# Weighing each stick-breaking tile one slot later on GpSimd: tile c+4 in slot c instead of tile c+5

### What is the reference?

```python
def stick_breaking(q, k, v, q_pos, k_pos):
    z = jnp.einsum('bqhd,bkhd->bhqk', q, k).astype(jnp.float32) * (HEAD_DIM ** -0.5)
    mask = k_pos[None, :] < q_pos[:, None]
    log_keep = jnp.where(mask, jax.nn.log_sigmoid(-z), 0.0)
    after = lax.cumsum(log_keep, axis=3, reverse=True) - log_keep
    w = jnp.where(mask, jnp.exp(jax.nn.log_sigmoid(z) + after), 0.0)
    return jnp.einsum('bhqk,bkhd->bqhd', w.astype(v.dtype), v)
```

### What does the change do?

In slot c GpSimd weighs tile c+4 where it weighed tile c+5. The tiles, their number and all waits stay; what moves is the place of each weighing against the other two things that GpSimd does in the same slots, the gating product `gate_o` and the low part of a weight chunk, `split_lo`. Tile c+5, which stood ahead of these in slot c, now stands behind them in slot c+1.

```diff
             for c in range(SLOT_0, SLOTS_ALL):
                 sample.gpsimd(pool, c)
-                if 0 <= c + 5 < SB_SLOTS:
-                    weigh(c + 5)
+                if 0 <= c + 4 < SB_SLOTS:
+                    weigh(c + 4)
                 for n in m_steps(c, M_MULT):
                     gate_o(n)
                 for j in splits(c):
                     flow.split_lo(pool, j)
```

### Where does the old version spend its time?

How to read it: one execution, slowest core, us unless ns; L and a number is a source line. 1 busy time by engine, 2 the same in 40 slices (tenths; PEclk the granted TensorE clock), 3 DMA queues, 4 the chain that set the end, 5 groups by cost and what they waited for, 6 DMA issues and landing times.

```text
span 1475.8 us, 23501 instructions
## 1 busy us (share of the span) xinstructions
PE 1374.2 (93%) x7794; PEld 1168.6 (79%) x7794; DVE 1028.8 (70%) x1467; ACT 892.5 (60%) x1927; POOL 582.1 (39%) x481
## 2 busy tenths in 40 slices
PE   3999887999989999879999999999999999999988
PEld 3887775888878878768977999888888777878867
DVE  4666664677667666552578777888888888888931
ACT  5653333555545445432667777877777788888831
POOL 2120000210201101032657655686556676666742
PEclk9999998999999999989999999999999999999999
DMA  7126556555635555385788875666675655445633
GB/s 274 38 93 223 209 207 184 156 149 145 177 115 162 147 147 153 125 245 163 200 230 238 242 228 161 197 198 182 203 208 157 180 178 150 133 133 153 188 117 107
DMA packets 267534, 254.37 MB, mean 172 GB/s; under 512 B 22448, under 2 KB 198184, under 8 KB 266648
## 3 DMA queue, kind: packets, MB, share of 16 engines
q1 hardware_dynamic: 267416, 252.88, 57.6%
HBM read 165.84 MB, written 87.16 MB: 171 GB/s over the span
## 4 chain that ended last, share of the span: by engine, by line
PE 40%; issue 6%; POOL 4%; DVE 3%; ACT 2%; DMA 2%; SPq 1%; POOLq 0%; DVEq 0%; ACTq 0%
PE c_flow L2102 6%; PE c_turn L2069 6%; PE c_flow L2104 6%; PE c_flow L2103 6%; PE c_score L2057 3%; PE c_o L2083 3%; PE c_score L2058 3%; PE c_o L2082 3%; POOL c_weight L1881 3%; DMA c_o_in<-oT 1%; POOL f_w_lo L1385 1%; ACT cache_k_rows L1910 1%; POOL c_o_in L1888 1%; PE c_flow L2117 1%; DVE f_kept L1990 1%
## 5 line engine op out<-in xcount | busy, mean ns | idle before, releaser
L1881 POOL TENSOR_TENSOR c_weight<-cache_k_rows,f_kept 128x512 f32<-128x512 f32 (+2 forms) x320 | 304.8, 980 | 75.5 <-PE c_turn L2069 61.9
L1990 DVE TENSOR_TENSOR_SCAN f_kept<-f_keep,f_kept,c_score 128x513 f32<-128x513 f32 x192 | 245.2, 1277 | 35.1 <-ACT cache_k_rows L1910 28.9
L1385 POOL TENSOR_TENSOR f_w_lo<-f_w_raw,f_w_hi 128x1024 fp32r<-128x1024 f32 x64 | 155.1, 2424 | 244.2 <-ACT f_w_hi L1381 244.2
L1918 ACT ACTIVATE c_w_hi<-c_turn 128x512 fp32r<-128x512 f32 (+1 forms) x320 | 171.7, 537 | 90.2 <-PE c_turn L2069 86.9
L1998 DVE TENSOR_TENSOR c_w_lo<-c_turn,c_w_hi 128x512 fp32r<-128x512 f32 (+1 forms) x320 | 191.2, 597 | 49.2 <-ACT c_w_hi L1918 45.6
L1910 ACT ACTIVATE cache_k_rows<-c_score 128x512 f32<-128x512 f32 (+2 forms) x320 | 174.0, 544 | 36.8 <-POOL c_weight L1881 36.7
L2069 PE MATMUL c_turn<-ident,c_weight 128*128 128x128 f32 x1088 | 172.6, 274 | 9.3 <-POOL c_weight L1881 6.8
L1907 ACT ACTIVATE f_keep<-c_score 128x512 f32<-128x512 f32 (+2 forms) x320 | 171.6, 536 | 14.7 <-PE c_score L2060 7.7
L76 POOL TENSOR_TENSOR w_w_lo<-w_w_raw,w_w_hi 128x1024 fp32r<-128x1024 f32 x18 | 43.3, 2408 | 345.1 <-ACT w_w_hi L71 345.1
L104 PE MATMUL b_ps<-XH,w_w_hi 128*128 128x512 f32 (+1 forms) x480 | 178.8, 373 | 0.0
L106 PE MATMUL b_ps<-XH,w_w_lo 128*128 128x512 f32 (+1 forms) x480 | 169.9, 354 | 0.0
(11 more groups left out here) (238 smaller groups left out, 3134.7 us busy)
## 6 DMA issues: line engine op xcount, KB each, us to landing
f_k<-k_parts SPq DMA_DIRECT2D x80, 256.0 KB, 4.0
f_v<-v_parts SPq DMA_DIRECT2D x80, 256.0 KB, 2.8
f_w_raw<-in_w_in SPq DMA_DIRECT2D x32, 512.0 KB, 4.8
f_q<-q_parts SPq DMA_DIRECT2D x64, 256.0 KB, 5.4
f_w_raw<-in_w_out SPq DMA_DIRECT2D x32, 512.0 KB, 4.1
w_w_raw<-in_w_in SPq DMA_DIRECT2D x18, 512.0 KB, 4.7
k_parts<-b_part SPq DMA_DIRECT2D x16, 512.0 KB, 3.1
v_parts<-b_vpart SPq DMA_DIRECT2D x16, 512.0 KB, 3.5
```

What stands on the lines that cost most here:

```text
L1881: pool.tensor_tensor(weight[:, u.number % 2, j, 0:n], take[:, j, 0:n], kept[:, j, 1:n + 1], ALU.mult).then_inc(weighted, 1)
L1918: act.activation(w_hi[n][:, cols], turn_ps[c % 2][:, cols], ACT.Copy).then_inc(hi_ready, 1)
L1990: dve.tensor_tensor_scan(kept[:, j, down], keep[:, c % 2, down], score[c % 2][:, 0:1].to_broadcast([P, n]), above, ALU.mult, ALU.bypass).t ...
```

### How fast was the old version?

| what | before |
|---|---|
| device time, median of 3 | 1478.21 us (1476.59 to 1478.79) |
| profiled execution, own time / span | 1477.97 us / 1475.8 us |
| TensorE matmul busy, whole span | 1374.2 us (93%) |
| VectorE / ScalarE / GpSimd busy | 1028.8 / 892.5 / 582.1 us |
| from 1050 to 1200 us (150 us of the sweep) | TensorE 144.72, VectorE 125.28, ScalarE 116.72, GpSimd 95.11 us busy |
| first and last weighing | 701.4 and 1408.8 us |
| TensorE's idle time that ended with a weighing | 11.5 us before weight loads, 6.8 us before matmuls |

### What was expected?

The prediction took TensorE to bound the sweep, so its added waits lengthen the time: about 50 splits at a mean of 0.8 us, 40 us, come to 1518 us. It predicted 1516 us, range 1490 to 1545 us.

### What happened to the run time?

The edit cost 6.6% of the run time.

| what | before | after |
|---|---|---|
| device time, median | 1478.79 us (1476.59 to 1482.5, 5 runs) | 1577.01 us (1571.48 to 1581.25, 5 runs) |
| ratio, 95% interval | | 1.0661 (1.064 to 1.0682) |
| profiled execution, span | 1475.8 us | 1569.3 us |
| TensorE matmul busy | 1374.2 us (93%) | 1398.1 us (89%) |
| GpSimd busy | 582.1 us | 578.4 us |

The kernel became 98 us slower. The work is the same 23501 instructions; GpSimd alone has another order.

What follows compares the result with a forecast made beforehand.

Steps and rivals of the forecast that it cites:

- the chain: Behind a GpSimd weight split: late weighing, sigmoid 2.7 us later, its scan late, TensorE's scores waiting 1.2 us.
- 0.8 us for each split: Mean TensorE loss over about 50 splits in the sweep, allowing for looser meetings and replaced waits: 40 us.
- the 1.2 us of the one window: At the split of slot c shown: TensorE's scores of tile c+11 wait 1.2 us for the late scan.
- the first turn of a unit: TensorE's turn needing all four weighings: loses in the same way when the split falls just ahead; no size given.
- the way to the other side: Slots between ScalarE and TensorE swallow most delays, unit turn frees the split: about 1473 us; chance 0.06 faster, 0.10 within 0.2%.

### Why was the prediction wrong in size and right in kind?

**The main cause.** GpSimd runs its program in order, and about 50 times in the sweep it stands idle at the low part of a weight chunk until ScalarE has made the high part; the change puts one weighing more behind that wait (a weighing is the product that makes the weights of one tile). With only the weight splits ahead of a weighing, and the gating products put back, the kernel took 1572.21 us against 1480.33 us: the splits alone make 91.9 us of the 98 us. In the split that was followed through the trace, a tile whose scan had ended at 1044.02 us was weighed at 1052.58 us: GpSimd idled 6.39 us and split for 2.37 us with that tile ready.

**Right: that it would be slower, and the chain.** It was forecast that behind a split the sigmoid that reuses the late tile's buffer would start 2.7 us late, the scan behind it too, and TensorE would wait before the scores that need the scan. In the changed kernel ScalarE idled 2.55 us before that sigmoid. With this chain alone (the sigmoid made to wait for one weighing more, GpSimd's order as before) the kernel took 1565.86 us against 1477.3 us, and all of its growth lies three slots behind a split, where the chain ends.

**Wrong: 0.8 us for each split.** The step that failed is the mean. The forecast worked out 1.2 us from one split, took off a third because not each split would meet TensorE so closely, and came with 50 splits to 40 us. The runs gave 91.9 / 50 = 1.8 us for each split with the splits alone behind the change, and 1.7 us with the chain alone. No row had shown the slack that was taken off. There was little waiting to replace: TensorE's matmuls waited for a scan 11 times before, 7.3 us in total. And no kind of split was free of the cost: of the 49 that could be followed in the changed kernel, the 18 in the third slot of a unit of four tiles cost 3.0 us each, the other 31 cost 1.5 us each. With the chain alone TensorE waited 51.9 us for a scan and 12.8 us for a sigmoid before the scores, about 1.3 us for each of 50 splits, close to the 1.2 us of the one window; most of the other 0.4 us is longer records at half clock (17 us in sum, told below). So the reduction was not borne out, and the 1.2 us lacked what follows a wait.

**Wrong: the first turn of a unit, named and not priced.** A turn is TensorE's transpose of a tile's weights, and the first of a unit needs all four weighings. The forecast said that these turns lose in the same way when the split falls just ahead, and gave them no term. The program's slot numbers put 18 of the about 50 splits in the third slot of a unit, where the next turn needs the tile that moves behind the split. The very split from which the forecast was worked out was one of them: TensorE waited 2.40 us at that turn, and not at all at the scores for which 1.2 us were forecast. In all it waited 57.1 us before turns, against 6.8 us in the kernel before. With the last tile of each unit alone weighed early again the kernel took 1524.76 us against the 1577.01 us of the change, which is half of the loss back. The turns are still not the cause by themselves: with more buffers, so that sigmoid and scan no longer waited for the late weighing, the kernel took 1556.32 us against 1480.33 us. Either way to TensorE is enough for most of the loss.

**Not in the forecast: the gating products.** These other products of GpSimd also came to stand ahead of a weighing, and wait for transfers. With them alone ahead, and the weight splits put back, the kernel lost 16 us (1493.62 against 1477.3 us), with GpSimd waiting 63.1 us for the transfers, against 30.4 us before. Beside the splits they add only some 6 us (98.2 less 91.9); why they add less there was not shown.

**Not in the forecast: what a wait costs behind it.** Of the 94 us by which the sweep grew, 70.5 us are idle time of TensorE; in the other 23.5 us its own records are longer. The mean granted clock of the sweep fell from 1.00 to 0.98: in the trace it stands at half in 11 stretches of the sweep after, and in one before. Shape by shape, 21 us of the growth of the records lie in those that began at half clock, and under 2 us in all others. After one wait of 2.40 us the matmuls of 128 x 512 took 0.63 us where they took 0.39 us before and after. The Trainium skill says on its page TensorE: Matmul & The Clock Gate, in Part 1 on the HAM clock gate, that the clock gate that follows the engine's activity lets through half of the pulses or all of them, and never a share between; the trace agrees, as its records hold 0.5 and 1.0 and nothing between.

**Wrong: the way to the other side.** The forecast left 16% to no loss at all, should the one or two slots between ScalarE and TensorE swallow the delay. They swallow a part, as the forecast's own 2.7 us at the sigmoid and 1.2 us at the scores had it, and not most of the cost: with the chain alone, in the split that was followed, 2.59 us of idling before the sigmoid became 1.45 us before the scores, and the sweep grew by 85 us. Nor did the gain that was to come on the other side show: GpSimd waited 69.7 us for turns before its weighings, against 61.9 us before.

### What carries over to other kernels?

On an engine that runs in order, look at what stands behind its longest waits: idle time of an engine with a low busy share (39% here) costs nothing only as long as nothing that is ready is queued behind it. Before moving an operation behind such a wait, count how often the wait occurs, follow every consumer of what is delayed to the engine that sets the time, and price each way in the slots where it is tightest; do not discount a delay seen in one window without a row that shows the slack. And count the periods against each other: that 18 of about 50 splits stood just ahead of a unit's end was to be read from the program.

### What did the runs show of the hardware?

TensorE's clock fell in the sweep where it had hardly done so before: in the trace the granted clock falls to half 11 times from 700 to 1509 us, and once in the sweep of the kernel before. Around one wait of the kernel after, three neighbouring stretches (columns as in the view of the sweep above):

```profile
1076.00:1083.00 7.00, 5.06 (x27) 3.82 (x25) 4.55 (x6) 3.71 (x7) 3.00 (x2) 1.00 0.39 142
1083.00:1088.00 5.00, 4.54 (x16) 3.74 (x17) 3.15 (x3) 2.28 (x4) 4.61 (x5) 0.66 0.68 211
1088.00:1093.00 5.00, 5.00 (x27) 4.07 (x26) 3.27 (x4) 4.18 (x9) 0.89 (x1) 1.00 0.04 5
```

and the time line inside them:

```profile
1083.46 1.07 PE L2069 MATMUL c_turn<-ident,c_weight 128*128 128x128 f32 x4 [2.40 <-POOL c_weight L1881]
...
1085.19 0.63 PE L2102 MATMUL c_flow<-XH,f_w_hi 128*128 128x512 f32 x1
...
1088.66 0.39 PE L2102 MATMUL c_flow<-XH,f_w_hi 128*128 128x512 f32 x1
```

The wait lies partly in the first stretch: from 1076 us TensorE was busy without a gap until 1081.06 (the 5.06 us of that stretch), and then it waited 2.40 us in one piece. Its clock went to half (from 2.4 to 1.2 GHz), and back within the 5 us that followed. In the kernel with more buffers the clock fell more often still:

```profile
700.00:1500.00 800.00, 727.95 (x4056) 614.91 (x4056) 598.38 (x754) 557.01 (x1138) 463.74 (x402) 0.96 0.57 166
```

Its mean of 0.96 is the lowest of these kernels in the sweep, although its TensorE waited less in total (69.4 us before turns, 2.2 us at the scores) than that of the changed kernel. Nine of the 11 falls after the change came soon behind a single wait of 1.9 us or more. But not every such wait was followed by one: after the wait of 2.40 us that ended at 1053.72 us, shown above, the turn took 0.66 us and not 1.07 us. What tells the two apart was not tried.
